# Two transformer blocks on one core: sums of squares in four column groups, the substitution ordered earlier, transfers on two queues, tiles at other addresses

## The chip, the cores and the metric

The kernel runs on one core of a Trainium2 chip. Its time is the device time of one execution in microseconds (us); the median of several executions is compared. The engines are PE (matmuls), DVE (vectors), ACT (activations), POOL and SP; a page of the profile describes one execution, and the trace holds its single instructions.

## What is computed

The input is 512 tokens of 1024 features in fp32. A first block does norm, spatial gating and forgetting attention (8 heads each), an output product, and a feed-forward network of 2816 channels with a convolution. A second block follows, in which half of the heads are a gated delta rule (4 heads, keys and values of 128) and half are differential attention (4 heads, each with two queries and keys of 64). The change touches the norms of queries and keys in both, the delta rule's triangular solve, and the start of the differential attention:

```python
def gated_deltanet_group(...):
    q = l2norm(q.reshape(b, t, DN_HEADS, DN_HEAD_K)) * (DN_HEAD_K ** -0.5)
    k = l2norm(k.reshape(b, t, DN_HEADS, DN_HEAD_K))
...
def diff_attention_group(...):
    q = rmsnorm(q.reshape(b, t, DF_HEADS, 2, DF_HEAD_QK), q_gain) * (DF_HEAD_QK ** -0.5)
    k = rmsnorm(k.reshape(b, t, DF_HEADS, 2, DF_HEAD_QK), k_gain)
...
        p = jax.nn.softmax(jnp.where(mask, s, neg), axis=-1)
        wts = p[:, :, 0] - lam * p[:, :, 1]
```

Each norm needs, for every token and head (or half head), the sum of squares over 128 (or 64) features.

## The kernel before

Activations lie transposed: a tile is 128 features on the partitions by 512 tokens. A product of a 1024-row weight with all tokens gives one such tile from eight parts; each part multiplies one 128x128 weight block three times (`three`, L672: high by high, high by low, low by high, in fp32r, 512 columns each), so a tile is 24 matmuls. Weights stream from HBM in units of 128x1024 through a ring of four slots: SP loads RAW when a slot is freed (L636), POOL loads the rounded HI (L654), and DVE makes LO = RAW - HI (`ring_low`, L1643). In the up half of the feed-forward network the products read the activations GH and GL (high and low part), in the down half AH and AL. `place` gives the tiles their addresses one after another; `arena` is the start of a region that the stages reuse, and AH, AL, MH, ML and all tiles of the second mixer lie in it.

The order of work is written by hand: MIX2_ORDER is a list of (what, n) items, and each engine walks the same list and does its share of each item. In the part that matters:

- `_projections` orders the twelve query, key and value tiles of the delta rule (kqv 0 to 11). Tiles 4 to 7 are the queries. ACT squares each (SQ2), and `head_sums` (L928, item l2s) sums the squares per head on PE with `token_sums` (L727 to L732): for each 128 tokens an fp32 matmul with the square as the stationary operand and one or two columns of ones moving, so that the sums come out with tokens on the partitions, as `l2r` and `qr` need them (called columns below).
- `_diff_values` orders the differential attention's values (dfv, eight half units of 12 matmuls into four banks, evacuated as DV by ACT, L1481), and between them the delta rule's matrices: decay and Gram products (GK), then NT is stored to HBM in eight small transfers (gather 0, L1462) and read back rearranged as MS (gather 1, L1466); AQ is the query by key product (`query_products`, L973) and its decay on DVE (`decayed_products`, L1932); T2 turns keys and values (L987, L990; KBE, KDEC and VBT on DVE). `substitute` (item solve, L2011 to L2032, all on DVE) solves the 16x16 diagonal blocks of the triangular systems in MS, with the inverse in XS. ACT stores XS (scatter 0, L1469), and later reads it back as XI in eight small transfers (scatter 1, L1475), from which the inverse of whole chunks is built up (items X, Y, ...; DVE transposes XI at L2009, PE multiplies at L1007).
- QUERIES_KEYS orders the eight query and key tiles of the differential attention (dfqk 0 to 7, eight parts each). The first of these wait on PE for DV to leave its banks (`tiles_freed`). ACT squares each tile (SQD, L1494), `qk_sums` (L936) sums on PE by `token_sums` (two half heads, so two columns), `qr` takes the root on ACT (L1497) and the reciprocal on DVE (L2119), and kn and rs spread it over the keys and rows (RS, L1504).
- `_attention` orders slots n: scores A (`df_scores`, L1093), Exps on ACT (L1547), difference D on DVE (L2058 to L2061), turn B (`df_turn`, L1104, copied out by ACT as PT, L1557), attend C (`df_attend`). `_last_norms` puts the norms of the second half of the query and key tiles (`qr 1`, rs, kn 2 and 3) into the first slots. ACT loads a table when it goes from Sqrt to Exp or back (ACT_TABLE_LOAD in the rows).

Of the kernel before, what the change touches and what calls it, by code (L numbers as in the profile page):

```python
# [115 lines left out]
def _last_norms(slots):  # L116

    slots[0] = [("z", (0, 0)), ("P", 0), QUERIES_KEYS[-1], ("qr", 1), ("rs", 2)] + slots[0]
    slots[1] += [("P", 1), ("kn", 2)]
    slots[2].insert(0, ("rs", 3))  # L120
    slots[3] += [("P", 2), ("kn", 3)]
    return slots
# [20 lines left out]
def _queries_keys():  # L143

    order = []
    for n in range(9):
        for part in range(KC if n < 8 else 2):
            order.append(("dfqk", (n, part)))
            if (n, part) == (5, 0):
                order.append(("qr", 0))  # L150
            elif (n, part) in ((5, 4), (6, 0)):
                order.append(("kn", n - 5))
# [120 lines left out]
def _projections():  # L273

    order = [("ba", 0), ("rows", 0)]
    for t in range(12):
        if t in (6, 10):
            order.append(("l2r", t // 4 - 1))
# [11 lines left out]
        if 6 <= t <= 9:  # L290
            order.append(("l2s", t - 2))
# [8 lines left out]
def _diff_values():  # L300
# [4 lines left out]
               [("AQ", 2), ("T2", 0), ("AQ", 3)], [("solve", 0), ("scatter", 0)]]  # L305
# [3 lines left out]
def _ring(order):  # L309
# [33 lines left out]
    + _prepare(0, QUERIES_KEYS[24:43])  # L343
    + _prepare(2, QUERIES_KEYS[43:-1])
# [12 lines left out]
def build(nc, x_t, wstream, params, consts, sgw_t, sgb, out_t):  # L357
    with ExitStack() as ctx:
        here = [16512]
# [22 lines left out]
        PAR = place("PAR", [P, NPAR], F32)  # L382
# [5 lines left out]
        KB = 1024  # L388

# [52 lines left out]
        SQ2 = place("SQ2", [P, 2, T], F32, TR + 13 * KB)  # L442
# [8 lines left out]
        SQD = place("SQD", [P, 2, T], F32, X_AT)  # L451
# [37 lines left out]
        GNEG = CON[:, K_GNEG:K_GNEG + P]  # L489

# [119 lines left out]
        def _(sp):  # L610
# [21 lines left out]
            with sp.Fori(1, UNITS // 4) as i:  # L632
                for s in range(RING):

                    sp.wait_ge(unit_done, 4 * i + (s - RING + 1))
                    sp.dma_start(RAW[:, s, :],  # L636
                                 wstream[bass.ds(2 * i + s // 2, 1), :, 1024 * (s % 2):1024 * (s % 2 + 1)]
                                 .rearrange("o p n -> p (o n)")).then_inc(w_landed[s], 16)
# [26 lines left out]
        def _(pe):  # L665
# [61 lines left out]
            def token_sums(out, src, groups=ONES[:, 0:1]):  # L727

                n = groups.shape[1]
                for b in range(NB):  # L730
                    mm = pe.matmul(out[:, n * b:n * (b + 1)], src[:, P * b:P * (b + 1)], groups, start=True, stop=True)  # L731
                return mm  # L732
# [195 lines left out]
            def head_sums(t):  # L928
                pe.wait_ge(l2_sq, t - 3)
                token_sums(PS[7][:, NB * t:NB * (t + 1)], SQ2[:, t % 2, :]).then_inc(l2_mm, 1)  # L930
# [5 lines left out]
            def qk_sums(n):  # L936
                pe.wait_ge(qn_sq, n + 1)
                if n == 0:
# [1388 lines left out]
```

## Time and profile before

| | |
|---|---|
| Median of 3 runs | 912.04 us (910.96 to 912.51) |
| The profiled execution | 914.05 us, its span 911.1 us |
| PE busy | 894.8 us, 98% of the span |
| DVE busy | 555.2 us, 61% |
| ACT busy | 291.6 us, 32% |
| DMA | 154.73 MB, mean 170 GB/s |
| PE in the chain that ended last | 87% |

A share is busy time over the span. PE's records can overlap, since a matmul may start before the end of the one ahead of it; spacings between starts say more than single durations. The chain that ended last follows each piece of work back to what released it. In a timeline, `x4` merges instructions of one kind that follow each other, and the bracket gives the idle time before them and what ended it. ACTq and SPq are the DMA queues that ACT and SP feed.

### The profile page before, as it was taken

The page shows a single profiled execution, that of the slowest core. Times are in us where ns is not written, and L with a number is a line of the kernel's source. Part 1 is how long each engine was busy: PE and PEld are TensorE (multiplying, and loading weights), DVE is VectorE, ACT ScalarE, POOL GpSimd, SP SyncE. Part 2 cuts the span into 40 slices and gives each one's busy share as a digit, 9 for nine tenths or more (in the row PEclk, how much of TensorE's full clock was granted, in tenths as well). Part 3 has the DMA queues.
Part 4 walks back from the last instruction along what each step waited for, and adds up shares of the span by engine and source line. Part 5 has one row for each costly group of instructions (what it writes and reads, how often), then busy time and mean ns, then how long its engine had stood idle before and what let it go on. Part 6 is the DMA issues. An engine that isn't in the chain of part 4 may idle for free.

```text
span 911.1 us, 13462 instructions
## 1 busy us (share of the span) xinstructions
PE 894.8 (98%) x4595; PEld 718.6 (79%) x4595; DVE 555.2 (61%) x972; ACT 291.6 (32%) x594; POOL 72.4 (8%) x138
## 2 busy tenths in 40 slices
PE   9999998999999999999999999999999999999998
PEld 7887776687888888888888888888888777567877
DVE  7248467346877777776653344397787463875554
ACT  6234456523322222222210111253221113454710
POOL 0000000000110001000010000000000000000000
PEclk9999999999999999999999999999999999999999
DMA  8766543253766555566555655568555232221553
GB/s 273 243 193 190 160 139 116 89 158 128 234 198 198 195 184 188 196 200 198 185 185 192 193 195 198 169 217 256 185 151 168 87 94 93 93 82 59 182 190 137
DMA packets 53861, 154.73 MB, mean 170 GB/s; under 512 B 9628, under 2 KB 15020, under 8 KB 53688
## 3 DMA queue, kind: packets, MB, share of 16 engines
q1 hardware_dynamic: 22320, 75.70, 26.3%
q0 software_dynamic: 19008, 69.21, 23.3%
q10 hardware_dynamic: 12488, 9.19, 3.3%
q8 instruction: 30, 0.49, 0.2%
q14 instruction: 15, 0.12, 0.0%
HBM read 149.60 MB, written 4.49 MB: 169 GB/s over the span
## 4 chain that ended last, share of the span: by engine, by line
PE 87%; DVE 5%; issue 3%; ACT 2%; DMA 2%; DVEq 0%; SPq 0%; POOLq 0%; ACTq 0%
PE bank L672 75%; DMA HI<-wstream 1%; PE bank L731 1%; DVE LO L1643 1%; PE bank L1113 1%; PE bank L809 1%; PE bank L1093 1%; PE bank L833 1%; PE bank L823 1%; DMA RAW<-wstream 1%; PE bank L1104 1%; PE bank L1024 0%; DVE SQ L1625 0%; PE bank L1046 0%; ACT GH L1234 0%
## 5 line engine op out<-in xcount | busy, mean ns | idle before, releaser
L672 PE MATMUL bank<-GH,HI 128*128 128x512 f32 (+1 forms) x724 | 293.0, 405 | 1.5 <-issue 1.5
L672 PE MATMUL bank<-GH,LO 128*128 128x512 f32 (+1 forms) x724 | 281.9, 389 | 0.0
L672 PE MATMUL bank<-GL,HI 128*128 128x512 f32 (+1 forms) x724 | 281.3, 389 | 0.0
L1643 DVE TENSOR_TENSOR LO<-RAW,HI 128x1024 fp32r<-128x1024 f32 x88 | 107.5, 1222 | 118.2 <-DMA HI<-wstream 117.2
L672 PEld LDWEIGHTS bank<-GH,HI 128*128 128x128 f32 x724 | 136.0, 188 | 36.8 <-issue 10.1
L672 PEld LDWEIGHTS bank<-GH,LO 128*128 128x128 f32 x724 | 135.9, 188 | 28.9
L672 PEld LDWEIGHTS bank<-GL,HI 128*128 128x128 f32 x724 | 136.3, 188 | 23.5
L654 POOL DMA_DIRECT2D HI<-wstream x132 | 69.8, 529 | 814.0 <-PE bank L672 804.1
L1355 ACT ACTIVATE YC<-AB,PAR 128x512 f32<-128x512 f32 x44 | 36.0, 818 | 140.6 <-DVE AB L1807 140.6
L672 PE MATMUL bank<-AH,HI 128*128 128x512 f32 x176 | 69.3, 394 | 0.0
L672 PE MATMUL bank<-AH,LO 128*128 128x512 f32 x176 | 69.0, 392 | 0.0
L672 PE MATMUL bank<-AL,HI 128*128 128x512 f32 x176 | 68.3, 388 | 0.0
L1807 DVE TENSOR_TENSOR AB<-bank,RB 128x512 f32<-128x512 f32 x44 | 30.4, 691 | 48.5 <-PE bank L672 48.4
L1801 DVE TENSOR_TENSOR LO<-RAW,HI 128x1024 fp32r<-128x1024 f32 x44 | 53.6, 1218 | 3.7 <-DMA HI<-wstream 3.7
L1234 ACT ACTIVATE GH<-X,SM 128x512 fp32r<-128x512 f32 x8 | 5.8, 724 | 105.1 <-DVE X L1865 105.1
L672 PEld LDWEIGHTS bank<-AH,LO 128*128 128x128 f32 x176 | 33.0, 188 | 7.7
L672 PE MATMUL bank<-HI,GH 128*128 128x512 f32 x96 | 38.2, 398 | 0.8 <-DVE LO L1650 0.8
L672 PEld LDWEIGHTS bank<-AL,HI 128*128 128x128 f32 x176 | 33.0, 188 | 7.4
L672 PEld LDWEIGHTS bank<-AH,HI 128*128 128x128 f32 x176 | 33.1, 188 | 6.6
L672 PE MATMUL bank<-LO,GH 128*128 128x512 f32 x96 | 37.4, 390 | 0.0
L672 PE MATMUL bank<-HI,GL 128*128 128x512 f32 x96 | 37.4, 389 | 0.0
L1818 DVE SCALAR_TENSOR_TENSOR YC<-AB,PAR,YC 128x512 f32<-128x512 f32 x44 | 33.1, 751 | 6.0 <-DVE YC L1814 0.3
(310 smaller groups left out, 1159.0 us busy)
## 6 DMA issues: line engine op xcount, KB each, us to landing
RAW<-wstream SPq DMA_DIRECT2D x135, 512.0 KB, 3.7
HI<-wstream POOLq DMA_DIRECT2D x132, 512.0 KB, 4.9
X<-x_t SPq DMA_DIRECT2D x8, 256.0 KB, 7.5
NCB<-out_t ACTq DMA_DIRECT2D x8, 256.0 KB, 4.0
out_t<-X ACTq DMA_DIRECT2D x8, 256.0 KB, 5.6
XR<-out_t ACTq DMA_DIRECT2D x8, 256.0 KB, 3.6
out_t<-XR SPq DMA_DIRECT2D x7, 256.0 KB, 3.4
EG<-out_t ACTq DMA_DIRECT2D x1, 1024.0 KB, 4.6
```

Of the source, the lines that this page charges most:

```text
L654: pool.dma_start(HI[:, s, :], wstream[bass.ds(2 * i + s // 2, 1), :, 1024 * (s % 2):1024 * (s % 2 + 1)] .rearrange("o p n -> p (o n)")).th ...
L672: mm = pe.matmul(out, a, b, start=(first and n == 0), stop=(last and n == 2))
L731: mm = pe.matmul(out[:, n * b:n * (b + 1)], src[:, P * b:P * (b + 1)], groups, start=True, stop=True)
L809: mm = pe.matmul(PS[2 + e][:, 0:w], q[r, 4 + p, P * i:P * (i + 1)], k[r, p, 0:w], start=(part == 0), stop=(part == 2))
L823: mm = pe.transpose(PS[4 + e][:, P * j:P * (j + 1)], P1[:, 2 * (n % 2) + e, P * j:P * (j + 1)], IDENT)
L833: mm = pe.matmul(PS[6][64 * e:64 * e + 64, P * j:T], VB[:, j, P * p + 64 * e:P * p + 64 * (e + 1)], PT1[:, e, j, P * j:T], start=(j == 0), ...
L1093: pe.matmul(score_bank(n, c)[:, 0:P * (i + 1)], DQ[64 * c:64 * c + 64, h, blk(i)], DK[64 * c:64 * c + 64, h, 0:P * (i + 1)], start=True, s ...
L1355: act.activation(YC[:, gv, :], AB[:, gv, 2:T + 2], ACT.Identity, scale=PAR[:, bass.ds(6 * t + (C_FCW + 3 * gv + 2), 1)], bias=PAR[:, bass. ...
L1643: dve.tensor_tensor(LO[:, u % RING, :], RAW[:, u % RING, :], HI[:, u % RING, :].bitcast(F32), ALU.subtract).then_inc(unit_split, 1)
L1801: dve.tensor_tensor(LO[:, slot, :], RAW[:, slot, :], HI[:, slot, :].bitcast(F32), ALU.subtract).then_inc(unit_split, 1)
L1807: dve.tensor_tensor(AB[:, gv, 2:T + 2], up_bank(G_UP + 2 * tt + gv)[:, :], RB[:, :], ALU.mult)\
L1818: dve.scalar_tensor_tensor(YC[:, gv, :], AB[:, gv, 0:T], PAR[:, bass.ds(6 * t + (C_FCW + 3 * gv), 1)], YC[:, gv, :], ALU.mult, ALU.add).th ...
```

## The change

1. Sums of squares. The twelve `token_sums` become three rounds. In `four_sums` a block of 128x32 ones (or halves) is stationary and the four square tiles move, 512 columns each, every one into its own 32 output partitions of bank 7. ACT copies the bank to SBUF (items l2c, qc), and `turned_rows` turns the four blocks of 128 columns on PE (l2t, qt), so that tokens lie on the partitions again. The tiles of squares are four deep where they were two. The round for the delta rule stands after kqv 9, the rounds for the differential attention after dfqk part (4, 5) and in slot 0; `qr 1`, rs and kn 2, 3 move later in the slots.
2. The order around the substitution. `solve` and `scatter 0` go before the last half unit of dfv and AQ 2, T2 0, AQ 3 behind it.
3. Gather and scatter: four of the eight transfers are issued by SP, between its weight loads, and four by ACT.
4. Addresses: the first tiles begin 128 bytes later, PAR moves behind the arena, and the arena begins at a multiple of 512 bytes (it began 448 past one). X, GH, GL, RAW, HI and CON go from 128 to 256 bytes past a multiple of 512.

The diff, with the small changes of semaphore counts left out:

```diff
 def _last_norms(slots):
 
-    slots[0] = [("z", (0, 0)), ("P", 0), QUERIES_KEYS[-1], ("qr", 1), ("rs", 2)] + slots[0]
-    slots[1] += [("P", 1), ("kn", 2)]
-    slots[2].insert(0, ("rs", 3))
-    slots[3] += [("P", 2), ("kn", 3)]
+    slots[0] = [("z", (0, 0)), ("P", 0), QUERIES_KEYS[-1], ("qc", 1)] + slots[0]
+    slots[1] = [("qt", 1)] + slots[1] + [("P", 1), ("qr", 1)]
+    slots[2] += [("rs", 2)]
+    slots[3] += [("P", 2), ("kn", 2)]
+    slots[4] = [("rs", 3)] + slots[4] + [("kn", 3)]
     return slots
...
-            if (n, part) == (5, 0):
+            if (n, part) == (4, 5):
+                order.append(("qc", 0))
+            elif (n, part) == (4, 7):
+                order.append(("qt", 0))
+            elif (n, part) == (5, 0):
                 order.append(("qr", 0))
...
-        if t in (6, 10):
-            order.append(("l2r", t // 4 - 1))
+        if t in (6, 11):
+            order.append(("l2r", t // 8))
...
-        if 6 <= t <= 9:
-            order.append(("l2s", t - 2))
+        if t == 9:
+            order += [("l2s", 0), ("l2c", 0)]
+        if t == 10:
+            order.append(("l2t", 0))
...
-               [("AQ", 2), ("T2", 0), ("AQ", 3)], [("solve", 0), ("scatter", 0)]]
+               [("solve", 0), ("scatter", 0)], [("AQ", 2), ("T2", 0), ("AQ", 3)]]
...
-        here = [16512]
+        here = [16640]
...
-        PAR = place("PAR", [P, NPAR], F32)
...
         arena = here[0]
         KB = 1024
+        assert arena % 512 == 0, arena
+        PAR = place("PAR", [P, NPAR], F32, arena + 118 * KB)
+        assert arena + 118 * KB + 4 * NPAR <= 229368, arena
...
-        SQ2 = place("SQ2", [P, 2, T], F32, TR + 13 * KB)
+        SQ2 = place("SQ2", [P, 4, T], F32, TR + 13 * KB)
...
-        SQD = place("SQD", [P, 2, T], F32, X_AT)
+        SQD = place("SQD", [P, 4, T], F32, X_AT)
...
+        ONES32, HALF32 = CON[:, K_ONE:K_ONE + 32], CON[:, K_HALF + 48:K_HALF + 80]
...
-            with sp.Fori(1, UNITS // 4) as i:
+            def load(i, s):
...
+            with sp.Fori(1, U_DFQK // 4) as i:
                 for s in range(RING):
...
+                    load(i, s)
+            for u in range(U_DFQK, U_DFQK + 8):
+                load(u // 4, u % 4)
+                if u == U_DFQK + 1:
+                    sp.wait_ge(nt_made, NB)
+                    for q in range(4, P // SUB):
+                        r = slice(SUB * q, SUB * (q + 1))
+                        sp.dma_start(sub_blocks(896, q), NT[r, :, :, r].rearrange("p h b t -> p (h b) t"))\
+                          .then_inc(scratch_stored, 16)
+                elif u == U_DFQK + 5:
+                    sp.wait_ge(scratch_stored, STORED_XS)
+                    sp.wait_ge(zero_made, 2)
+                    for q in range(4, P // SUB):
+                        r = slice(SUB * q, SUB * (q + 1))
+                        sp.dma_start(XI[r, :, :, r].rearrange("p h b t -> p (h b) t"), sub_blocks(960, q))\
+                          .then_inc(scratch_landed, 16)
+            with sp.Fori(U_DFQK // 4 + 2, UNITS // 4) as i:
+                for s in range(RING):
+                    load(i, s)
...
+            def four_sums(out, tiles, groups):
+
+                for j in range(4):
+                    mm = pe.matmul(out[32 * j:32 * j + 32, :], groups, tiles[:, j, :], start=True, stop=True)
+                return mm
+
+            def turned_rows(out, rows):
+
+                for b in range(NB):
+                    mm = pe.transpose(out[:, P * b:P * (b + 1)], rows[:, P * b:P * (b + 1)], IDENT)
                 return mm
...
-            def head_sums(t):
-                pe.wait_ge(l2_sq, t - 3)
-                token_sums(PS[7][:, NB * t:NB * (t + 1)], SQ2[:, t % 2, :]).then_inc(l2_mm, 1)
+            def head_sums():
+                pe.wait_ge(l2_sq, 4)
+                four_sums(PS[7], SQ2, ONES32).then_inc(l2_mm, 1)
+
+            def head_sums_turned():
+                pe.wait_ge(l2_rt, 1)
+                turned_rows(PS[7], SQ2[:, 0, :]).then_inc(l2_mm, 1)
...
-            def qk_sums(n):
-                pe.wait_ge(qn_sq, n + 1)
-                if n == 0:
+            def qk_sums(g):
+                pe.wait_ge(qn_sq, 4 * g + 4)
+                if g == 0:
                     pe.wait_ge(tiles_freed, FREED_DFV + 4)
-                token_sums(PS[6][:, 8 * n:8 * (n + 1)], SQD[:, n % 2, :], HALF[:, 0:P:HD]).then_inc(qn_mm, 1)
+                else:
+                    pe.wait_ge(qn_made, 2)
+                four_sums(PS[7], SQD, HALF32).then_inc(qn_mm, 1)
+
+            def qk_sums_turned(g):
+                pe.wait_ge(qn_rt, 2 * g + 1)
+                turned_rows(PS[7], RS).then_inc(qn_mm, 1)
...
+                else:
+                    pe.wait_ge(qn_made, 4)
...
+                        pe.wait_ge(l2_rc, 1)
...
-                    if n >= 1 and part == (5 if n < 8 else 1):
-                        qk_sums(n - 1)
+                    if (n, part) in ((4, 5), (8, 1)):
+                        qk_sums(n // 4 - 1)
...
-                        if n >= 6:
-                            act.wait_ge(l2_mm, n - 5)
-                        act.activation(SQ2[:, n % 2, :], tile_of(n), ACT.Square).then_inc(l2_sq, 1)
+                        act.activation(SQ2[:, n - 4, :], tile_of(n), ACT.Square).then_inc(l2_sq, 1)
+                elif what == "l2c":
+                    act.wait_ge(l2_mm, 1)
+                    act.activation(SQ2[:, 0, :], PS[7][:, :], ACT.Copy).then_inc(l2_rt, 1)
...
                 elif what == "gather" and n == 0:
                     act.wait_ge(nt_made, NB)
-                    for q in range(P // SUB):
+                    for q in range(4):
                         r = slice(SUB * q, SUB * (q + 1))
                         act.dma_start(sub_blocks(896, q), NT[r, :, :, r].rearrange("p h b t -> p (h b) t"))\
                            .then_inc(scratch_stored, 16)
...
                 elif what == "scatter":
                     act.wait_ge(scratch_stored, STORED_XS)
                     act.wait_ge(zero_made, 2)
-                    for q in range(P // SUB):
+                    for q in range(4):
                         r = slice(SUB * q, SUB * (q + 1))
...
-                        act.activation(SQD[:, m % 2, :], tile, ACT.Square).then_inc(qn_sq, 1)
+                        elif m >= 4:
+                            act.wait_ge(qn_mm, 1)
+                        act.activation(SQD[:, m % 4, :], tile, ACT.Square).then_inc(qn_sq, 1)
+                elif what == "qc":
+                    act.wait_ge(qn_mm, 2 * n + 1)
+                    if n:
+                        act.wait_ge(qn_bc, 2)
+                    act.activation(RS[:, :], PS[7][:, :], ACT.Copy).then_inc(qn_rt, 1)
                 elif what == "qr":
-                    act.wait_ge(qn_mm, 4 * n + 4)
-                    act.activation(QKC[:, 32 * n:32 * (n + 1)], PS[6][:, 32 * n:32 * (n + 1)], ACT.Sqrt,
-                                   bias=EPSC[:, 2:3]).then_inc(qn_rt, 1)
+                    act.wait_ge(qn_mm, 2 * n + 2)
+                    act.activation(QKC[:, 32 * n:32 * (n + 1)].rearrange("p (j b e) -> p j b e", j=4, b=NB),
+                                   PS[7][:, :].rearrange("p (b j e c) -> p j b e c", b=NB, j=4, e=2)[:, :, :, :, 0],
+                                   ACT.Sqrt, bias=EPSC[:, 2:3]).then_inc(qn_rt, 1)
```

Three places show how the instructions stand. First ACT from the gather to the first square of the differential attention. The four DMAs out_t<-NT store the systems, MS<-out_t reads them back, DV<-bank evacuates the values, out_t<-XS stores the solution. Before:

```order
L1462 DMA out_t<-NT 16x16x16 [waits nt_made]
L1462 DMA out_t<-NT 16x16x16 x7
L1451 ACT_TABLE_LOAD
L1451 ACTIVATE SM<-SM 128x16 [waits beta_made]
L1466 DMA MS<-out_t 128x256 [waits scratch_stored]
L1481 ACTIVATE DV<-bank,SM 128x512 [waits tile_done,rcol_made]
L1481 ACTIVATE DV<-bank,SM 128x512 [waits tile_done] x2
L1481 ACTIVATE DV<-bank,SM 128x512 [waits unit_done]
L1469 DMA out_t<-XS 128x256 [waits xs_made]
L1494 ACTIVATE SQD<-DQ 128x512 [waits x_spilled,gemm_freed]
```

and in the changed kernel:

```order
L1522 DMA out_t<-NT 16x16x16 [waits nt_made]
L1522 DMA out_t<-NT 16x16x16 x3
L1511 ACT_TABLE_LOAD
L1511 ACTIVATE SM<-SM 128x16 [waits beta_made]
L1526 DMA MS<-out_t 128x256 [waits scratch_stored]
L1529 DMA out_t<-XS 128x256 [waits xs_made]
L1541 ACTIVATE DV<-bank,SM 128x512 [waits tile_done,rcol_made]
L1541 ACTIVATE DV<-bank,SM 128x512 [waits tile_done] x2
L1541 ACTIVATE DV<-bank,SM 128x512 [waits unit_done]
L1554 ACTIVATE SQD<-DQ 128x512 [waits x_spilled,gemm_freed]
```

Four stores have left ACT's queue, and the store of XS, which waits for the substitution, stands ahead of the four evacuations of DV.

Second, DVE in the same stretch; MEMSET XS begins the substitution, AQK<-bank is the decay of AQ. Before:

```order
L1643 TENSOR_TENSOR LO<-RAW,HI 128x1024 [waits w_landed1,hi_landed1,v_chain]
L1932 TENSOR_TENSOR AQK<-bank,AQK 128x512 [waits aq_mm,nt_made] x3
L1942 TENSOR_TENSOR KDEC<-bank,SM 128x512 [waits tk_mm]
L1945 TENSOR_TENSOR VBT<-bank,SM 128x512 [waits tv_mm]
L1932 TENSOR_TENSOR AQK<-bank,AQK 128x512 [waits aq_mm,nt_made]
L1643 TENSOR_TENSOR LO<-RAW,HI 128x1024 [waits w_landed2,hi_landed2]
L2013 MEMSET XS 128x256 [waits scratch_landed]
L2016 MEMSET XS 128x16 [waits v_chain]
L2019 TENSOR_SCALAR MX_S<-MS 128x16 [waits scratch_landed,v_chain]
```

and in the changed kernel, with the substitution's rows between:

```order
L1709 TENSOR_TENSOR LO<-RAW,HI 128x1024 [waits w_landed1,hi_landed1,v_chain]
L1998 TENSOR_TENSOR AQK<-bank,AQK 128x512 [waits aq_mm,nt_made] x2
L2079 MEMSET XS 128x256 [waits scratch_landed]
L2082 MEMSET XS 128x16 [waits v_chain]
L2085 TENSOR_SCALAR MX_S<-MS 128x16 [waits scratch_landed,v_chain]
...
L2098 TENSOR_TENSOR XS<-XS,MX_S 128x15 [waits v_chain]
L1709 TENSOR_TENSOR LO<-RAW,HI 128x1024 [waits w_landed2,hi_landed2]
L1998 TENSOR_TENSOR AQK<-bank,AQK 128x512 [waits aq_mm,nt_made]
L2008 TENSOR_TENSOR KDEC<-bank,SM 128x512 [waits tk_mm]
L2011 TENSOR_TENSOR VBT<-bank,SM 128x512 [waits tv_mm]
L1998 TENSOR_TENSOR AQK<-bank,AQK 128x512 [waits aq_mm,nt_made]
L1701 TENSOR_TENSOR DQ<-bank,RB 128x512 [waits unit_done]
```

The substitution comes after two of the four AQ decays; the low part of the next weight unit and the other decays come behind it.

Third, ACT in the first attention slots: SM<-bank is the Sqrt of `qr 1`, RS are its spreads, P and PB are the Exps of the two halves of a head. Before:

```order
L1494 ACTIVATE SQD<-DK 128x512 [waits qn_mm,gemm_freed]
L1497 ACTIVATE SM<-bank,SM 128x32 [waits qn_mm]
L1504 ACTIVATE RS<-SM 128x512 [waits qn_bc,qn_rc]
L1547 ACT_TABLE_LOAD
L1547 ACTIVATE P_110,SM<-bank,SM 128x128 [waits dmax]
L1547 ACTIVATE PB,SM<-bank,SM 128x128 [waits dmax]
L1547 ACTIVATE P_110,SM<-bank,SM 128x256 [waits dmax]
L1547 ACTIVATE PB,SM<-bank,SM 128x256 [waits dw_made,dmax]
L1504 ACTIVATE RS<-SM 128x512 [waits qn_bc,qn_rc]
L1547 ACTIVATE P_110,SM<-bank,SM 128x384 [waits dmax]
```

and in the changed kernel, where RS<-bank is the copy of the sums:

```order
L1554 ACTIVATE SQD<-DK 128x512 [waits qn_mm,gemm_freed]
L1559 ACTIVATE RS<-bank 128x512 [waits qn_bc,qn_mm]
L1613 ACT_TABLE_LOAD
L1613 ACTIVATE P_110,SM<-bank,SM 128x128 [waits dmax]
L1613 ACTIVATE PB,SM<-bank,SM 128x128 [waits dmax]
L1613 ACTIVATE P_110,SM<-bank,SM 128x256 [waits dmax]
L1613 ACTIVATE PB,SM<-bank,SM 128x256 [waits dw_made,dmax]
L1562 ACT_TABLE_LOAD
L1562 ACTIVATE SM<-bank,SM 128x32 [waits qn_mm]
L1613 ACT_TABLE_LOAD
L1613 ACTIVATE P_110,SM<-bank,SM 128x384 [waits dmax]
L1613 ACTIVATE PB,SM<-bank,SM 128x384 [waits dw_made,dmax]
```

The Sqrt has moved from ahead of the first Exp to between the Exps of slots 1 and 2, with a table load on either side.

## Rows read from the trace of the kernel before

**Rows 1.** The page: busy time, slices, groups (busy and mean ns, idle before).

```profile
PE 894.8 (98%) x4595; PEld 718.6 (79%) x4595; DVE 555.2 (61%) x972; ACT 291.6 (32%) x594; POOL 72.4 (8%) x138
...
PEclk9999999999999999999999999999999999999999
...
L672 PE MATMUL bank<-GH,HI 128*128 128x512 f32 (+1 forms) x724 | 293.0, 405 | 1.5 <-issue 1.5
...
L672 PE MATMUL bank<-AH,HI 128*128 128x512 f32 x176 | 69.3, 394 | 0.0
```

**Rows 2.** Waits of PE: us in total, times, longest.

```profile
PE bank L1104 <- ACT PT L1557: 2.5, 3, 1.1
...
PE bank L809 <- DVE KL L1742: 1.5, 1, 1.5
```

**Rows 3.** Chain of waits, 100 us of up, of down: start, us, what.

```profile
299.82 100.19 PE bank L672 x442
...
459.90 100.25 PE bank L672 x438
```

**Rows 4.** Chain of waits: sums, substitution, a score pair in the attention.

```profile
637.06 0.79 PE bank L731 x8
637.85 5.55 PE bank L672 x24
...
679.75 0.89 PE bank L973 x8
...
682.41 8.20 PE bank L672 x36
...
806.50 1.06 PE bank L1093 x4
807.56 0.89 PE bank L672 x3
```

**Rows 5.** Timeline of PE, first block: start, busy; two windows.

```profile
110.31 0.65 PE L833 MATMUL bank<-PT,VB 128*64 128x512 f32 x2
...
110.31 1.08 PE L833 MATMUL bank<-PT,VB 128*64 128x512 f32 x4
```

**Rows 6.** Timeline of PE, second mixer; [idle before <-releaser].

```profile
704.21 0.66 PE L1007 MATMUL bank<-XI,NT 64*64 64x32 f32 x16
...
736.13 0.60 PE L947 MATMUL bank<-CON,RS 128*128 128x128 f32 x4
...
780.76 0.41 PE L1104 MATMUL bank<-CON,P 128*128 128x128 f32 x2 [0.84 <-ACT PT L1557]
```

**Rows 7.** Timeline of ACT, gather to scatter (ACTq is its DMA queue).

```profile
670.57 4.50 ACTq L1462 DMA_DIRECT2D out_t<-NT  x8
...
676.34 0.36 ACTq L1466 DMA_DIRECT2D MS<-out_t  x1
676.39 0.22 ACT L1451 ACTIVATE SM<-SM 128x16 f32<-128x16 f32 x1
683.20 2.69 ACT L1481 ACTIVATE DV<-bank,SM 128x512 f32<-128x512 f32 x4 [6.60 <-PE bank L672]
693.22 0.36 ACTq L1469 DMA_DIRECT2D out_t<-XS  x1
```

**Rows 8.** Timeline of DVE, the same stretch.

```profile
674.82 0.18 DVE L1996 TENSOR_TENSOR SM<-SM 128x16 f32<-128x16 f32 x1
...
678.07 1.28 DVE L1932 TENSOR_TENSOR AQK<-bank,AQK 128x512 f32<-128x512 f32 x2
...
684.83 0.17 DVE L2019 TENSOR_SCALAR MX_S<-MS 128x16 f32<-128x16 f32 x1
...
703.30 1.30 DVE L2009 STREAM_TRANSPOSE XT<-XI 128x512 f32<-128x512 f32 x2 [3.43 <-DMA XI<-out_t]
```

**Rows 9.** DMA issues, 670 to 684: count, KB, median us to landing.

```profile
MS<-out_t ACTq DMA_DIRECT2D x1, 128.0 KB, 6.3
```

**Rows 10.** Timeline of ACT, first attention slots.

```profile
772.01 1.28 ACT L1547 ACT_TABLE_LOAD   x1
```

More of the change, by code:

```diff
@@ L342 @@
     + QUERIES_KEYS[:8] + [("T2", 1)] + QUERIES_KEYS[8:10] + [("scatter", 1)] + QUERIES_KEYS[10:21] + [("X", (0, 3)), ("X", (1, 3))] + QUERIES_KEYS[21:24]
-    + _prepare(0, QUERIES_KEYS[24:43])
-    + _prepare(2, QUERIES_KEYS[43:-1])
+    + _prepare(0, QUERIES_KEYS[24:45])
+    + _prepare(2, QUERIES_KEYS[45:-1])
     + _with_products(_last_norms(_attention(4)), _eighths(range(5))[1:36], [])
@@ L631, in _ @@
             load_x(7)
-            with sp.Fori(1, UNITS // 4) as i:
-                for s in range(RING):
[L635 to L638, printed above, removed]
+            def load(i, s):
+                sp.wait_ge(unit_done, 4 * i + (s - RING + 1))
+                sp.dma_start(RAW[:, s, :],
+                             wstream[bass.ds(2 * i + s // 2, 1), :, 1024 * (s % 2):1024 * (s % 2 + 1)]
+                             .rearrange("o p n -> p (o n)")).then_inc(w_landed[s], 16)
+            with sp.Fori(1, U_DFQK // 4) as i:
+                for s in range(RING):
+                    load(i, s)
[17 more added lines that the diff above has]
+                    load(i, s)
             for m in range(KC - 1):
@@ L731, in token_sums @@
                     mm = pe.matmul(out[:, n * b:n * (b + 1)], src[:, P * b:P * (b + 1)], groups, start=True, stop=True)
+                return mm
+            def four_sums(out, tiles, groups):
+                for j in range(4):
+                    mm = pe.matmul(out[32 * j:32 * j + 32, :], groups, tiles[:, j, :], start=True, stop=True)
+                return mm
+            def turned_rows(out, rows):
+                for b in range(NB):
+                    mm = pe.transpose(out[:, P * b:P * (b + 1)], rows[:, P * b:P * (b + 1)], IDENT)
                 return mm
@@ L1151, in _ @@
                         pe.wait_ge(r1_kept, 1)
+                        pe.wait_ge(l2_rc, 1)
                     product_tokens(U_DFV, DFV_BANKS, 2 * KC, (n,), (gemm_freed, G_DFQK))
                 elif what == "l2s":
-                    head_sums(n)
+                    head_sums()
+                elif what == "l2t":
+                    head_sums_turned()
+                elif what == "qt":
+                    qk_sums_turned(n)
                 elif what == "bt" and n == 0:
@@ L1491, in _ @@
                             act.wait_ge(x_spilled, 16 * (KC - 1))
-                        elif m >= 2:
-                            act.wait_ge(qn_mm, m - 1)
-                        act.activation(SQD[:, m % 2, :], tile, ACT.Square).then_inc(qn_sq, 1)
+                        elif m >= 4:
[6 more added lines that the diff above has]
+                    act.activation(RS[:, :], PS[7][:, :], ACT.Copy).then_inc(qn_rt, 1)
                 elif what == "qr":
-                    act.wait_ge(qn_mm, 4 * n + 4)
-                    act.activation(QKC[:, 32 * n:32 * (n + 1)], PS[6][:, 32 * n:32 * (n + 1)], ACT.Sqrt,
-                                   bias=EPSC[:, 2:3]).then_inc(qn_rt, 1)
+                    act.wait_ge(qn_mm, 2 * n + 2)
+                    act.activation(QKC[:, 32 * n:32 * (n + 1)].rearrange("p (j b e) -> p j b e", j=4, b=NB),
+                                   PS[7][:, :].rearrange("p (b j e c) -> p j b e c", b=NB, j=4, e=2)[:, :, :, :, 0],
+                                   ACT.Sqrt, bias=EPSC[:, 2:3]).then_inc(qn_rt, 1)
                 elif what == "rs" or (what == "kn" and n < 2):
@@ L2105, in _ @@
                 elif what == "l2r":
-                    dve.wait_ge(l2_mm, 4)
-                    dve.tensor_scalar(L2C[:, 4:8, :], PS[7][:, 16:32].rearrange("p (t b) -> p t b", b=NB),
+                    dve.wait_ge(l2_mm, 2)
+                    dve.tensor_scalar(L2C[:, 4:8, :],
+                                      PS[7][:, :].rearrange("p (b t c) -> p t b c", b=NB, t=4)[:, :, :, 0],
                                       P * P * EPS, P * P * EPS * EPS, ALU.mult, ALU.add).then_inc(l2_rc, 1)
                 elif what == "rk":
-                    dve.wait_ge(l2_rt, 1)
+                    dve.wait_ge(l2_rt, 2)
                     then(dve.tensor_tensor(COLS[:, :, 1, :], COLS[:, :, 1, :],
@@ L2117, in _ @@
                 elif what == "qr":
-                    dve.wait_ge(qn_rt, n + 1)
+                    dve.wait_ge(qn_rt, 2 * n + 2)
                     dve.reciprocal(QKC[:, 32 * n:32 * (n + 1)], QKC[:, 32 * n:32 * (n + 1)]).then_inc(qn_rc, 1)
```

## The prediction

> **What bounds the kernel now.** I read the page first: PE is busy 98% of the span, at the full granted clock in each of the 40 slices [rows 1]. So time is saved only by taking work off PE or by ending a wait of PE. The list of PE's waits comes next: the costliest group is 2.5 us, for turned attention weights, and no single wait is above 1.5 [rows 2]. The change can win little by ending waits; it must take work away, and it may add waits. I therefore went along the chain of waits, which is nearly all PE, through the stretches that the change edits (sums of squares, substitution, first attention slots), then read ACT's and DVE's timelines there.
>
> The profiled execution took 914.05 us, 2.0 above the median of 912.04. I make the sum against it and carry the difference over to the median. About 0.2%, or 1.8 us, is what a measurement here can tell from no change: faster means under 910.2, slower over 913.9.
>
> **Sums of squares: -5.4 us.** A `token_sums` is eight records on PE, since each of its four fp32 matmuls is recorded as two passes. What it really costs is read between product matmuls: the sums at 637.06 take 0.79 us and the 24 product matmuls behind them 5.55, together 6.34 us. At the 0.2267 to 0.2289 us that a product matmul takes in undisturbed stretches, the 24 need 5.44 to 5.49, say 5.46, which leaves 0.88 [rows 3, 4]. Twelve go: **-10.6**.
>
> Three rounds of `four_sums` and `turned_rows` come in. No row shows four column groups at work together, so I bound it. Two are shown: two records of 512 fp32 columns run at 110.31, two more follow, all four within 1.08 us [rows 5]; a matmul of 512 fp32 columns, two passes, thus takes about 0.85 us beside another one. A near relation is `df_scores`, two such matmuls in two row groups: 1.06 us of its own, and 0.21 more on the three product matmuls behind it (0.89 against 3 x 0.2267), 1.27 in all [rows 4]. If all four groups run together, a round costs that, 1.27; if in pairs, 0.85 more, 2.12; if one after another, 1.27 + 3 x 0.85 = 3.82. I take 1.27, because the nearest rows show complete overlap. Four turned blocks are the four records at 736.13, 0.46 us with the gap they leave [rows 6]. So 3 x (1.27 + 0.46) = **+5.2**, net -5.4. The ends are -2.9 (pairs) and +2.2 (singly). ACT's copies between sums and turn lie beside products: a whole tile (5.5 us) in the first round, two parts of one (1.4 us) in the second, against 0.67 us of ACT for 512 columns (2.69/4 [rows 7]). Without that cover each would stall PE by some 0.6.
>
> The Trainium skill, "TensorE: Matmul & The Clock Gate", Part 3 on packing small matmuls, says that three 32-column tiles gave 2.38 times the rate of one, not three times. By that share, an estimate from that page, the columns of four groups would take a quarter longer, +0.2 a round, and the sum would come out 0.6 higher. The two groups in the trace show no such loss; no run here has three or four.
>
> **Substitution ahead: +3.6 us.** The excerpts show that ACT's store of XS now stands in front of the four evacuations of DV, and that DVE runs the substitution before its next decay product. What PE needs: the first products of dfqk wait for the first DV to leave its bank. Before, DV was evacuated from 683.20 and XS stored at 693.22 [rows 7]; DV waited for nothing but PE. Now the chain is: MS lands, substitution, XS store, DV.
>
> When does MS land? The eight NT stores held ACT's queue from 670.57 to 675.07; MS was issued at 676.34 and took 6.3 us [rows 7, 9]. With four stores on each queue the last should be in by 674.5, and MS goes as soon as the ACTIVATE behind beta (DVE L1996, 674.82 [rows 8]) is over, at about 675.2. That is 1.1 us sooner, and level with the next RAW and HI loads, not behind them; I take 4.0 us to landing, nearer to the 3.2 that the earliest start of the substitution (below) would leave it than to 6.3, since it no longer comes last. So MS is there at 679.2. DVE would be free before: ACT's ACTIVATE is no longer held up by the stores (676.39 before, 675.05 now), and what follows it, up to AQ 0 and 1 at 679.35, moves up by 1.35 to 678.0; two memsets of 0.4 make 678.4 the earliest start. The substitution began at 684.83 and its XS was stored at 693.22, so it took 8.35 us [rows 7, 8]. XS is then made at 687.55, its store issued by 687.95, and the first DV (2.69/4 = 0.67) is out at 688.7.
>
> PE by then: the last half unit of dfv (12 matmuls, 2.7 us) from 679.75, then AQ 2, T2 0 and AQ 3 (2.66 us, 679.75 to 682.41 before), ready for dfqk at 685.1 [rows 4]. **Wait: 3.6 us.** From the earliest start, 678.4, it is 2.8; with MS at 6.3 us it is 5.9. All of this stretch comes 1.8 us sooner by the first round of sums, PE and DVE alike, which changes nothing in the difference.
>
> Behind the wait are queued, on ACT, the other DV and the square of DQ; on DVE, the low part of the unit that PE needs two units later, 10 us of cover.
>
> **Transfers on two queues: 0.** The sum has their gain in MS. XI's landing held up DVE's transposes (3.43 us idle, to 703.30 [rows 8]), but PE took up the Y products at 704.21 without a wait [rows 6], so an earlier landing buys PE nothing. XI's second half is now issued on SP behind a RAW load of the same queue, once product 1 is done, some 5.5 us before Y reaches PE; at 4 to 5.5 us to landing it is just in time. Ends: 0 and +1. The next RAW load in SP's queue comes due a product later, and POOL's queue is as it was. The NT stores on SP (four at 0.56 us from 670.6) are out before the RAW load due at 675.2.
>
> **First attention slots: +0.3 us.** The Sqrt of `qr 1` now stands between the Exps of slots 1 and 2, so ACT loads a table (1.28 us [rows 10]) twice more. DVE's reciprocal for `qr` waits for it and holds the difference of slot 1 by about 1.0, and PE's turned block at 780.76, which already waits 0.84 [rows 6], by 0.7 to 1.1. Against that stands that the Exps of slot 0 start 0.7 sooner, their table loaded in the shadow, and that the sums and the turn, moved in here, take up part of the two waits. Following the slots I come to +0.3; ends -0.7 (those waits gone) and +2.9 (both loads in full and 0.3 more).
>
> **Aligned tiles: -1.0 us.** Down matmuls read AH and AL in the arena (448 bytes past a multiple of 512) and take 100.25/438 = 228.9 ns; up matmuls, from GH and GL (128 past), 100.19/442 = 226.7 [rows 3]. The arena now begins at a multiple of 512. 3 x 176 = 528 down matmuls [rows 1] read from it, 1.2 us at 2.2 ns, and the first block's output matmuls, 192 by the code, 0.4 more. I take -1.0, since of the cause nothing but the address is known; ends 0 and -1.6.
>
> **Sum:** -5.4 + 3.6 + 0 + 0.3 - 1.0 = **-2.5 us**: 911.55 for a run like the profiled one, **909.5** on the median.
>
> **The rivals.**
> 1. *The four column groups don't run together.* One after another: +2.2 in place of -5.4, sum +5.1, **917.1**, slower. It decides from about 2.1 us for a round's sums, where the sum is zero. For it: nothing in the trace shows more than two at once. Against it: those two show no queueing [rows 5]. Chance 7%. In pairs: sum 0.0, **912.0**, another 7%.
> 2. *MS lands late again.* It is issued at the same moment as RAW and HI loads, and it took 6.3 us behind them. Wait 5.9, sum -0.2, **911.8**, no change. 13%.
> 3. *The wait brings the lower clock.* All slices are at the full clock, but no PE wait was longer than 1.5 us [rows 1, 2]; one of 3.6 to 5.9 is new. At the lower level, half, the next 60 product matmuls would cost 60 x 0.227 = 13.6 us more, **923.1**; the next 21, 4.8 more, **914.3**. 5%. The Trainium skill, "TensorE: Matmul & The Clock Gate", its table of what to do, warns of pauses of about this length; no run shown has one.
> 4. *No wait at all*: the edit does what its words say, the substitution being done when PE needs the bank. That takes 3.6 us off a chain whose core is 8.35. Sum -6.1, **905.9**. 9%.
> 5. *Alignment helps every product.* GH and GL move too, from 128 to 256 past; 3 x 724 = 2172 matmuls of the commonest form read them [rows 1]. If that gives 2.2 ns again, 4.8 more: sum -7.3, **904.7**. For it, only the 2.2 seen between two addresses; against it, 256 is no multiple of 512 either. 9%.
>
> **How the numbers follow.** My forecast has the other 50%; its own range, from the ends of wait, slots and tiles, is 907.5 to 912.0, some 36 points of it under 910.2 and 14 within. Faster: 36 + 9 + 9 = 0.54. Same: 14 + 7 + 11 of rival 2 = 0.32. Slower: 7 + 5 + 2 of rival 2 (late MS and dear slots together) = 0.14. Leaving out rival 5, the serial groups and the dearer half of rival 3, under 2 in 10, the range is 905.5 to 913.5.
>
> **What would show it.** Right: three groups of four column-group sums, each lengthening its gap between products by some 1.3 us, and turns by 0.46; a new PE wait of about 3.6 us ahead of the first dfqk product, released by ACT's DV; down matmuls near 226.7 ns; two more table loads on ACT in the first slots. Wrong, if the sums take over 2 us a round, if the new wait is missing or near 6 us, if the clock falls behind it, or if up matmuls speed up as well.

## The result and the profile after

The changed kernel takes 916.25 us (median of 4 runs, 914.97 to 916.90) against 911.9 before: the ratio is 1.0045, 95% interval 1.0029 to 1.0061. It is slower by 4.3 us; the forecast was 2.5 us faster, with 0.14 on slower. The page of the changed kernel answers to [rows 1]:

```profile
PE 891.0 (97%) x4535; PEld 712.2 (78%) x4535; DVE 555.1 (61%) x972; ACT 295.6 (32%) x599; POOL 72.4 (8%) x138
...
PEclk9999998999999999999999999999998999999999
```

PE has 3.8 us less to do, and yet the span is longer, 914.5 against 911.1. In two slices the granted clock is below full. The waits of PE in the changed kernel say where the time is:

```profile
PE bank L702 <- ACT DV L1541: 6.7, 1, 6.7
PE bank L1156 <- ACT PT L1623: 3.6, 3, 1.9
```

One wait of 6.7 us is new: the first dfqk products wait for ACT to evacuate DV. That is the wait that the prediction put at 3.6. The chain of waits of the changed kernel shows its links, and before them the first round of sums (L767 are the four column groups, L773 the turned blocks, L702 the product matmuls, which stood at L672):

```profile
639.04 1.00 PE bank L767 x8
640.03 5.68 PE bank L702 x24
645.71 0.44 PE bank L773 x4
...
668.42 4.60 DMA out_t<-NT
673.04 5.40 DMA MS<-out_t
...
686.93 0.36 ACTq L1529
687.39 0.70 ACT DV L1541
688.13 8.46 PE bank L702 x24
```

The last store of NT lands at 673.02, MS takes 5.40 us more, then come the substitution on DVE, the store of XS (L1529) and the first DV. Behind the wait, 24 product matmuls take 8.46 us, where 24 x 0.2267 = 5.44 would be usual: 3.0 us are lost there. Busy time by stretch (PE, PEld, DVE, ACT, POOL, then PEclk, the share of DMA, GB/s) shows why:

```profile
676.00:681.00 5.00, 5.00 (x35) 4.53 (x34) 2.16 (x10) 0.00 (x0) 0.53 (x1) 1.00 0.39 124
682.00:688.00 6.00, 0.00 (x0) 0.00 (x0) 5.32 (x22) 0.61 (x2) 0.00 (x0) 0.64 0.28 94
688.00:692.00 4.00, 3.87 (x9) 3.11 (x10) 2.42 (x5) 1.81 (x4) 0.00 (x0) 0.50 0.05 16
692.00:694.00 2.00, 2.00 (x6) 1.52 (x6) 0.00 (x0) 0.00 (x0) 0.00 (x0) 0.51 0.00 0
694.00:700.00 6.00, 6.00 (x32) 5.03 (x31) 3.34 (x6) 0.63 (x1) 0.53 (x1) 1.00 0.34 100
155.00:161.00 6.00, 6.00 (x24) 3.32 (x24) 3.97 (x13) 3.93 (x14) 0.00 (x0) 0.50 0.00 0
```

PE is idle from 682 to 688; within that the granted clock falls, and until 694 PE works at 1.2 GHz in place of 2.4. So the new order seems to cost 6.7 + 3.0 = 9.7 us. The last row is another half-clock stretch, in the first block, where the profile of before has the full clock (1.00 from 155 to 160). It costs this execution some 0.7 us against the profiled one of before: the same matmuls start 0.82 us earlier than there at 70 us, and 0.13 earlier at 166.

### The profile page after: what moved, and what is told of

Same layout as the page of the kernel before. It is cut to its first block, busy times and chain, and to the rows that moved or that the text cites. A ratio compares the mean times of both kernels' runs of the same rounds, so it can differ in the third digit from the quotient of the medians.

```text
span 914.5 us, 13323 instructions
## 1 busy us (share of the span) xinstructions
PE 891.0 (97%) x4535; PEld 712.2 (78%) x4535; DVE 555.1 (61%) x972; ACT 295.6 (32%) x599; POOL 72.4 (8%) x138
## 4 chain that ended last, share of the span: by engine, by line
PE 85%; DVE 6%; DMA 3%; issue 3%; ACT 2%; ACTq 0%; DVEq 0%; SPq 0%; POOLq 0%
PE bank L702 74%; DMA HI<-wstream 1%; PE bank L851 1%; PE bank L875 1%; PE bank L1167 1%; PE bank L865 1%; DVE LO L1709 1%; PE bank L1145 1%; DMA MS<-out_t 1%; DMA RAW<-wstream 1%; PE bank L1156 1%; DMA out_t<-NT 1%; PE bank L1076 0%; DVE SQ L1691 0%; ACT GH L1293 0%
## 5 line engine op out<-in xcount | busy, mean ns | idle before, releaser
L702 PE MATMUL bank<-GH,HI 128*128 128x512 f32 (+1 forms) x724 | 293.8, 406 | 7.6 <-ACT DV L1541 6.7
L702 PE MATMUL bank<-GH,LO 128*128 128x512 f32 (+1 forms) x724 | 282.8, 391 | 0.0
L702 PE MATMUL bank<-GL,HI 128*128 128x512 f32 (+1 forms) x724 | 282.3, 390 | 0.0
L702 PEld LDWEIGHTS bank<-GH,HI 128*128 128x128 f32 x724 | 136.6, 189 | 44.9 <-issue 10.9
L702 PEld LDWEIGHTS bank<-GH,LO 128*128 128x128 f32 x724 | 136.6, 189 | 29.3
L702 PEld LDWEIGHTS bank<-GL,HI 128*128 128x128 f32 x724 | 137.0, 189 | 24.1
L702 PE MATMUL bank<-AH,HI 128*128 128x512 f32 x176 | 68.5, 389 | 0.0
L702 PE MATMUL bank<-AL,HI 128*128 128x512 f32 x176 | 68.5, 389 | 0.0
L702 PE MATMUL bank<-AH,LO 128*128 128x512 f32 x176 | 68.5, 389 | 0.0
L702 PE MATMUL bank<-HI,GH 128*128 128x512 f32 x96 | 38.0, 396 | 1.7 <-DVE LO L1716 1.7
L702 PEld LDWEIGHTS bank<-AL,HI 128*128 128x128 f32 x176 | 33.0, 188 | 6.9
L702 PEld LDWEIGHTS bank<-AH,LO 128*128 128x128 f32 x176 | 33.0, 188 | 6.8
L702 PEld LDWEIGHTS bank<-AH,HI 128*128 128x128 f32 x176 | 33.0, 188 | 6.8
L702 PE MATMUL bank<-HI,GL 128*128 128x512 f32 x96 | 37.4, 390 | 0.0
L702 PE MATMUL bank<-LO,GH 128*128 128x512 f32 x96 | 37.4, 389 | 0.0
```

The lines of the kernel that those rows point to most:

```text
L702: mm = pe.matmul(out, a, b, start=(first and n == 0), stop=(last and n == 2))
```

## The experiments

The theory was that the order around the substitution costs 9.7 us, two thirds as a wait and one third through the clock, and that the other parts of the change gain about 5.5. The rivals: the loss sits in the attention slots or the sums; or the clock falls for another reason than the wait.

### The old order, with all the rest of the change

```diff
-               [("solve", 0), ("scatter", 0)], [("AQ", 2), ("T2", 0), ("AQ", 3)]]
+               [("AQ", 2), ("T2", 0), ("AQ", 3)], [("solve", 0), ("scatter", 0)]]
```

> Theory (the new order makes one PE wait of 6.7 us ahead of the first dfqk product, and some 3.0 us more are lost to the lower clock behind it): with the old order and everything else of the change kept, both go, 9.7 us less than the changed kernel, about 906.5 us, and no stretch at half clock near 690 us. Rival (most of the loss sits elsewhere, in the table loads of the attention slots or in the sums): over 911 us.

Measured: 906.56 us (906.03 to 906.59), ratio 0.9937, interval 0.9924 to 0.9950. The waits of PE in this version have nothing from ACT's DV any more; the longest lines are

```profile
PE bank L1156 <- ACT PT L1623: 3.5, 3, 1.9
PE bank L702 <- issue: 1.6, 2, 1.4
```

The order alone thus makes the difference between 5.5 us faster and 4.3 us slower. This version is faster than both kernels.

### The old kernel, with the new order alone

The same line of the order, changed the other way in the kernel before.

> The kernel before with the new order alone. Theory: one PE wait of 7.4 us (MS by the old transfers 6.3 us) and 3 us of clock, 922 us. Rival (the order costs only with the split transfers): within 2 us of 912.

Measured: 921.20 us (918.98 to 923.95), ratio 1.0100, interval 1.0083 to 1.0116. So the order is dear with the old transfers too, and the rival falls. The wait is 6.2 us, less than the 7.4 expected, since MS took about 5.2 and not 6.3. Behind it 24 product matmuls take 7.46 us, 2.0 over the usual 5.44, where 3 were expected:

```profile
690.80 7.46 PE bank L672 x24
```

The timelines of ACT and of DVE:

```profile
670.01 4.71 ACTq L1462 DMA_DIRECT2D out_t<-NT  x8
...
675.98 0.36 ACTq L1466 DMA_DIRECT2D MS<-out_t  x1
```

```profile
681.22 0.17 DVE L2019 TENSOR_SCALAR MX_S<-MS 128x16 f32<-128x16 f32 x1 [1.79 <-DMA MS<-out_t]
```

From the first store to the issue of MS it is 5.97 us here; in the changed kernel, with two queues, it is 6.10 (666.94 to 673.04, timeline of ACT):

```profile
666.94 2.10 ACTq L1522 DMA_DIRECT2D out_t<-NT  x4
...
673.04 0.36 ACTq L1526 DMA_DIRECT2D MS<-out_t  x1
```

So the second queue halved the issuing time and brought the last landing no sooner: it came at 673.02, 6.08 us after the first store, and with one queue MS had already been issued by then. The prediction had counted on 1.1 us from it. What keeps the last stores on two queues from landing sooner, no run tests.

### PE kept busy through the wait

In the changed kernel PE computes the AQ 3 products eight times over into the same bank, in place of once.

```diff
-                for h in range(4):
+                for h in list(range(4)) * (8 if b == 3 else 1):
```

> The changed kernel, in which PE repeats the AQ 3 products seven more times (some 6.2 us) where it would wait, so DV's release comes as late as before. Theory (it is the idle PE that brings the lower clock): no half clock near 690 us, 24 product matmuls in 5.5 us in place of 8.5, about 913.2 us. Rival (the clock falls for another reason, or PE's repeats don't fit the wait): 916 us or more.

Measured: 913.23 us (911.64 to 916.47, 12 runs), ratio 1.0014, interval 1.0002 to 1.0026; 3.0 less than the changed kernel. DV is released as late after the first store as in the changed kernel (20.7 and 20.5 us, 665.95 to 686.67 and 666.94 to 687.39), the products behind it take 5.75 us, and the clock stays at its higher level (chain; then stretches):

```profile
686.67 0.70 ACT DV L1541
...
687.41 5.75 PE bank L702 x24
```

```profile
682.00:687.00 5.00, 4.73 (x43) 4.54 (x41) 4.42 (x19) 0.33 (x1) 0.00 (x0) 1.00 0.07 22
687.00:692.00 5.00, 4.59 (x20) 3.82 (x21) 2.71 (x5) 2.09 (x4) 0.00 (x0) 1.00 0.07 26
```

So it was the idle PE that brought the lower clock, and its price is the 3.0 us. Repeated work that nobody needs makes the kernel faster than an idle PE does.

### Only the store of XS put back

DVE keeps the new order; on ACT the XS store goes behind the evacuations of DV.

```diff
-               [("solve", 0), ("scatter", 0)], [("AQ", 2), ("T2", 0), ("AQ", 3)]]
+               [("solve", 0)], [("AQ", 2), ("T2", 0), ("AQ", 3), ("scatter", 0)]]
```

> DVE keeps the new order, only the store of XS on ACT goes behind the four evacuations of DV. Theory (ACT's order is what holds PE): the wait for DV is gone and about 906.5 us. Rival (DVE's order holds PE as well: the last two AQ decays stand behind the substitution, and T2 1 needs their banks): the wait moves to T2 1, 8 products later, about 3.5 us, so about 910 us, hardly any loss to the clock.

Measured: 911.51 us (909.27 to 915.36, 12 runs), ratio 0.9994, interval 0.9982 to 1.0005. The rival's wait is there, at L1039, the turned keys of T2 1:

```profile
PE bank L1039 <- DVE AQK L1998: 3.7, 1, 3.7
```

and the clock was at 0.67 from 692 to 697, so "hardly any loss to the clock" was a miss, and a likely source of the 1.5 us over the rival's 910 (the profiled execution, of 915.36 us, is itself 3.9 over the median). ACT's queue is one half of the trouble, DVE's the other: whatever stands behind a substitution that waits for MS comes late.

### The weight loads held until MS is there

In the changed kernel SP and POOL issue one unit's RAW and HI load (1 MB) just before MS is issued at 673.04 (timelines of SP and of POOL):

```profile
671.60 25.35 SPq L644 DMA_DIRECT2D RAW<-wstream  x3
```

```profile
672.20 0.53 POOL L684 DMA_DIRECT2D HI<-wstream  x1 [5.82 <-PE bank L702]
```

Here both wait for MS.

```diff
+                if u == U_DFQK + 2:
+                    sp.wait_ge(scratch_landed, LANDED_MS)
                 load(u // 4, u % 4)
...
+                if u == U_DFQK + 2:
+                    pool.wait_ge(scratch_landed, LANDED_MS)
```

> The changed kernel, in which the RAW and HI loads that were issued just before MS wait until MS has landed. Theory (MS takes 5.4 us because it shares the DMA engines with those 1 MB): MS lands in about 3 us, the PE wait falls from 6.7 to about 4.3 us, and the time to about 913 or a little less. Rival (MS takes its time by itself, in the queue's own latency): MS still takes 5 us or more, the wait stays over 6 us, and the time at 916.

Measured: 911.17 us (908.94 to 913.44, 12 runs), ratio 0.9979, interval 0.9967 to 0.9991: 5.1 us under the changed kernel, more than the theory had asked for. Chain, then the waits of PE:

```profile
668.52 4.23 DMA out_t<-NT
672.77 2.09 DMA MS<-out_t
...
684.59 7.31 PE bank L713 x24
```

```profile
PE bank L713 <- ACT DV L1552: 3.0, 1, 3.0
```

MS takes 2.09 us in place of 5.40, so the other 3.3 were the company of the 1 MB. DVE now starts the substitution the moment it is free (675.00, 7.9 us after the first store; the prediction's earliest start is 7.8 after it), and the wait is 3.0 (2.8 there). Taken by itself, then, the wait's arithmetic held; the landing of MS did not. But even the wait of 3.0 us has the lower clock behind it (0.58 from 684 to 688), and the 24 products take 7.31 us, 1.9 over the usual. Wait and clock together are 4.9 us here and 9.7 in the changed kernel, a difference of 4.8 of the 5.1 measured.

### The three other parts, each alone in the old kernel

Sums in column groups alone: old order, old transfers, old addresses; `four_sums`, `turned_rows` and the later norms as in the change.

> The kernel before with the sums of squares in column groups (and the norms later in the slots) alone. Theory (rounds cost 1.20 + 0.45 us as in the changed kernel's trace, slots 0.3): 12 x 0.90 less 3 x 1.65 less 0.3, so 5.5 us less than before, about 906.5. Rival (the gain of the version with the old order, 5.5 us, is shared out as it adds up: 1.6 for the addresses and 3.9 for the sums): about 908.1.

Measured: 914.15 us, but from 906.58 to 919.60 in 12 runs; ratio 1.0004, interval 0.9969 to 1.0038, so nothing follows from the median. Five runs lie from 906.6 to 907.9, one at 911.5, six from 916.8 to 919.6; neither theory had foreseen that. The profiled execution took 917.74 us. Its waits and stretches:

```profile
PE bank L1037 <- DMA XI<-out_t: 2.3, 1, 2.3
```

```profile
700.50:703.80 3.30, 1.03 (x5) 0.53 (x3) 0.07 (x1) 0.27 (x1) 0.53 (x1) 1.00 0.83 225
704.00:706.00 2.00, 2.00 (x36) 1.48 (x34) 1.93 (x5) 0.35 (x1) 0.00 (x0) 0.96 0.95 215
706.00:716.00 10.00, 10.00 (x76) 6.81 (x76) 5.12 (x13) 0.28 (x1) 0.00 (x0) 0.50 0.18 66
```

The sums bring PE to the Y products sooner, and XI isn't there: 2.3 us of waiting, and behind it over 10 us at half clock. That is a wait that the kernel before didn't have (the Y row of [rows 6] shows none). PE is there at 701.5, 2.7 us sooner than before, while XI comes no sooner: DVE's transposes of it start at 703.74 (703.30 before), although its first transfer is issued 0.6 us earlier. That the short executions are those without this wait isn't shown; none of them was profiled.

Addresses alone:

> The kernel before with the new addresses alone. Theory (only matmuls that read the arena in the feed-forward and first output products gain 2.2 ns): 1.6 us less, about 910.4. Rival 1 (nothing): 912. Rival 2 (it brings lower-clock stretches in the first block, as the traces with it show at 155 to 161): a gain under 0.5 us and a granted clock under 0.998.

Measured: 910.99 us (910.00 to 913.39, 11 runs), ratio 0.9984, interval 0.9971 to 0.9997: 1.05 us less, between the theory's 1.6 and nothing; the interval runs from 0.3 to 2.6 us, so a gain of nothing is excluded, one of 1.6 is not. Granted clocks are 0.998 to 1.0, so rival 2 falls. Here 100.19 us of up and of down matmuls count 442 each, 0.2267 us; in the changed kernel 100.41 us of down matmuls count 443, also 0.2267 us each, as the up matmuls had before (there the down matmuls count 438, [rows 3]):

```profile
459.81 100.41 PE bank L702 x443
```

Transfers alone:

> The kernel before with gather and scatter on two queues alone. Theory (PE waits for neither MS nor XI): within 0.5 us of 912. Rival (the stores in SP's queue hold back weight loads): 1 us or more slower, with a PE wait for a low part LO.

Measured: 912.05 us (911.18 to 914.42, 12 runs), ratio 1.0003, interval 0.9991 to 1.0014: nothing, as the theory had it, and no wait for LO above the 0.9 that the first products have.

### Sums and addresses, without the two queues

The old order version again, but with all transfers on ACT's queue.

> The version with the old order, but with the old transfers as well (sums and addresses alone). Theory (the sums bring PE to the Y products sooner, and only the two queues bring XI there in time): a PE wait for XI of 1 to 2.5 us at Y in most executions, with a lower clock behind it, so a wide spread, some executions near 906, most 910 to 917. Rival (the spread of the sums alone had nothing to do with XI): a narrow spread at about 906.5, as with the two queues.

Measured: 907.31 us (906.07 to 913.01, 8 runs), ratio 0.9949, interval 0.9930 to 0.9969. The wait is there in the profile (of a run of 909.49):

```profile
PE bank L1039 <- DMA XI<-out_t: 2.4, 1, 2.4
```

but the clock stayed at 1.00 behind it. Four of the eight runs lie from 906.1 to 906.9, the others up to 913.0. So the wait for XI is shown in two builds, and with two queues it is 0.27 us (the old order version, timeline of PE; each build has its own line numbers):

```profile
698.72 0.66 PE L1059 MATMUL bank<-XI,NT 64*64 64x32 f32 x16 [0.27 <-DMA XI<-out_t]
```

"Most at 910 to 917" was wrong: a wait of 2.3 us had the lower clock behind it in one profile, one of 2.4 had not in the other. The two queues don't move the best time; they take away a wait that some executions pay for (the five of the old order version lie within 0.6 us).

### The new order, made cheap

Substitution ahead on DVE, XS store behind DV on ACT, and the loads held.

> The changed kernel with the substitution ahead on DVE, the XS store behind the evacuations of DV on ACT, and the RAW and HI loads issued next held until MS has landed. Theory (MS late and XS ahead of DV are the two things that made the new order dear): no PE wait over 1 us at dfqk or T2 1, no wait for XI, about 906 us. Rival (the held loads make the weights late, or T2 1 still waits for the AQ decays): a PE wait of 2 us or more for LO or AQK, 909 or more.

Measured: 907.02 us (906.32 to 910.54, 5 runs), ratio 0.9935, interval 0.9922 to 0.9948. No wait at dfqk, T2 1 or Y is among the seven longest groups of PE's waits, the shortest of which is 0.9 us; PE is busy for all of the 30 us from 676 to 706. With both causes gone, the order costs nothing, and it gains nothing measurable over the old order either.

### The attention slots

No run was made for the slots; the traces answer. The chain from the last sums to the third block of `df_attend` (C), before:

```profile
769.57 1.07 PE bank L731 x8
...
816.30 2.27 PE bank L1113 x20
```

and in the changed kernel:

```profile
771.26 1.11 PE bank L767 x8
...
819.79 2.27 PE bank L1167 x20
```

It is 48.53 us from start to start against 46.73, 1.80 more; in the old order version it is 48.71. The round of sums and its turn put in here less the `token_sums` taken out are 1.24 + 0.45 - 0.90 = 0.79 of that. So the later norms cost 1.0 to 1.2 us. They sit in one wait, at the second turned block, which is 1.91 where it was 0.84 ([rows 6]), 1.07 more. PE, then ACT with the two extra table loads, in the old order version:

```profile
773.97 0.41 PE L1156 MATMUL bank<-CON,P 128*128 128x128 f32 x2 [1.91 <-ACT PT L1623]
```

```profile
769.02 1.28 ACT L1562 ACT_TABLE_LOAD   x1
770.32 0.29 ACT L1562 ACTIVATE SM<-bank,SM 128x32 f32<-128x32 f32 x1
770.62 1.28 ACT L1613 ACT_TABLE_LOAD   x1
```

## Why the prediction was wrong

The mechanism was seen: that ACT's XS store would stand in front of DV and hold the first dfqk products. Its size was not, and nor was what it would bring with it. By the terms of the sum:

- *Sums of squares, -5.4.* In the first round the chain reads 1.00 + 5.68 - 24 x 0.2267 = 1.24 us for four groups, and 0.45 for the turn, against 1.27 and 0.46: all four groups run together. That is 12 x 0.88 - 3 x 1.69 = 5.5 us. The five short executions of the sums alone, with the later norms in them, gave 912.04 - 907.28 = 4.8 (907.28 is the middle one of the five). By the prediction's estimate from it, the Trainium skill's 2.38 for three tiles ("TensorE: Matmul & The Clock Gate", Part 3) would have made a round 0.2 dearer; the trace shows no such loss (1.24 against the 1.27 without it). Right, and rival 1 is out.
- *Substitution ahead, +3.6.* This step failed. It put the last NT store 3.9 us after the first issue; it was 6.1 (666.94 to 673.02). So MS was issued 6.1 us after the first store and not 4.6. It put MS at 4.0 us, a choice that no row gave; it was 5.40. Together that is 2.9 of the 3.1 by which the wait grew, from 3.6 to 6.7. With the loads held MS took 2.09 and the wait was 3.0. The prediction had said that MS, issued level with the weight loads, no longer came behind them; it did (1.4 us behind RAW, 0.8 behind HI), and with the 1 MB held back it took 3.3 less. That is rival 2, which had 13% and a wait of 5.9.
- *The clock.* The sum had nothing for it. 3.0 us were lost, or 13 product matmuls of 0.2267 at half clock; rival 3 had priced 21 and 60 of them, at 5%. It is rival 2 and rival 3 together that came, and the prediction had priced each alone: 3.6 + 3.1 + 3.0 = 9.7. A landing of MS in time would not have saved the forecast from this term either: the wait of 3.0 with the loads held still lost 1.9. The Trainium skill's warning about such pauses ("TensorE: Matmul & The Clock Gate", its table of what to do) agrees with the run in which PE was kept busy: 5.75 us for the 24 products in place of 8.46.
- *Transfers, 0.* Right alone (912.05). Wrong as an argument: "an earlier landing buys PE nothing" was read from a kernel in which PE came to Y later. With the sums cheaper PE waits 2.3 to 2.4 us for XI on one queue, 0.27 on two.
- *Attention slots, +0.3.* Too low: 1.0 to 1.2 us, within the ends given. The delay of the second turned block was seen and sized rightly (0.7 to 1.1 there, 1.07 by the trace); what was to stand against it bought nothing at that block.
- *Aligned tiles, -1.0.* 1.05 alone. Right; matmuls that read GH and GL stay at 0.2267, so rival 5 is out.

Put together: -5.5 + 9.7 + 1.1 - 1.05 = +4.25, with 4.3 measured; without the 9.7 it is -5.45, and the old order version was 5.5 faster. So close a fit is in part luck, since single executions spread by 2 us. The half-clock stretch at 155 to 161, 0.7 us in the profiled run, has no place in this sum, and it isn't the change's doing by anything shown: the old kernel with the new order alone has the first block's code unchanged, and its profile has it too (clock 0.51 from 155 to 160), while the profile of the addresses alone has not. Why some executions have it stays open.

## What to carry to other kernels

When work on a queue is put in front of what others wait for, price the whole chain that now stands in front, its transfers with all that moves beside them; 128 KB that took 2.09 us without a megabyte next to it took 5.40 with it. A wait of PE, where it is otherwise always busy, can cost more than its length, because the clock falls: 6.7 us cost 9.7 here, and 3.0 us cost 4.9. And a slack read from the kernel before is no longer there once another part of the same change has made PE faster.

## What the runs showed that was not expected

- Two queues for eight stores of 16 KB landed the last of them no sooner than one: 6.10 us from the first store to the issue of the read-back (6.34 in the old order version), against 5.97 (5.58 in the version with sums and addresses).
- 128 KB took 5.40 us beside 1 MB of loads and 2.09 us without.
- Waits of 2.3 us (sums alone, over 10 us at half clock behind it) and 2.4 us (sums and addresses, none) differ in what the clock did; from 155 to 161 it fell in some executions and not in others, though PE was as busy just before (3.48 of the 5 us from 150 in the changed kernel, where it fell, 3.49 in the kernel before, where it didn't).
- Repeating 28 matmuls that change nothing saved 3.0 us.
